# A hybrid decoder layer: squares of the residual rows on VectorE, cross-attention outputs transposed by DMA

### What is the reference?

```python
# x (8, 4096, 1024) f32, mem (8, 256, 1024) f32; rmsnorm = x * rsqrt(mean(x*x) + 1e-6) * gain
h = x
u = rmsnorm(h, norm_mix_pre)
proj = u @ w_in                      # conv inputs, q, three kinds of k and v, gates
y_conv = short_conv_mixer(bg, cg, xin, conv_w)
y_att = nsa_mixer(...)               # compressed, selected and window attention, 8 heads of 64, gated and summed
mixed = concatenate([rmsnorm(y_conv, norm_conv_out), rmsnorm(y_att, norm_attn_out)], axis=-1)
h = h + rmsnorm(mixed @ w_out, norm_mix_post)

hn = rmsnorm(h, norm_x_pre)          # the squares of residual rows, kind "x"
qx = hn @ w_q_x
px = softmax(qx . kx / 16)           # 4 heads of 256, 256 memory tokens
ox = px . vx
h = h + rmsnorm(ox @ w_o_x, norm_x_post)

hn = rmsnorm(h, norm_ffn_pre)        # the squares of residual rows, kind "f"
g, up = split(hn @ w_gate_up, 2)
out = h + rmsnorm((silu(g) * up) @ w_down, norm_ffn_post)
```

### Which lines change?

Five things change together. The sums of squares of the residual rows (kinds "x" and "f", 1024 wide, f32) are made by VectorE in one scalar-tensor-tensor operation with an accumulated output, and a buffer of the residual step takes its products; ScalarE no longer makes them. The transposes of the cross-attention outputs ("ox") are made by DMA, issued by SyncE, straight into the operand of the next product, in place of TensorE transposes with a ScalarE eviction. The input rows of chunk 1 are transposed by TensorE in place of DMA. The angles of the next chunk are placed at the start of the selected branch in place of 0.15 of its length. The places of the dense parts are given by a table of lags.

```diff
@@ -246,7 +246,7 @@
     slc = branch("slc", c)
     ahead = []
     if c + 1 < n:
-        ahead.append((0.15, (0.0, ("angles", c + 1))))
+        ahead.append((0.0, (0.0, ("angles", c + 1))))
         for tt in range(4):
             at = 0.02 + 0.02 * (5 + c) * tt if c < 3 else 0.3 + 0.15 * tt
             ahead += [(at, (0.8, ("sq", "a", c + 1, tt))), (at + 0.05, (0.5, ("unit", "a", c + 1, tt))),
@@ -345,9 +345,7 @@
     return out
-def lag(c):
-
-    return 0.05 + min(0.4, 0.1 * c)
+LAG = [0.0, 0.12, 0.25, 0.36, 0.43, 0.41, 0.45, 0.37, 0.36]
 def merged(n):
@@ -364,7 +362,7 @@
     place(memory_stages(), 0.3, 0.6)
     for c in range(n):
         place(attention_stages(c, n), c, 1.0)
-        place(dense_stages(c), c + 1 + lag(c), 0.97 + lag(c + 1) - lag(c))
+        place(dense_stages(c), c + 1 + LAG[c], 0.97 + LAG[c + 1] - LAG[c])
     return [stage for _, _, stage in sorted(placed)]
@@ -766,7 +764,7 @@
                 pe.wait_ge(*ev.at("mixed", c, 3))
                 pe.wait_ge(*ev.at("bank_read", "turn", "ya", c, tt))
             else:
-                pe.wait_ge(*ev.at("bank_read", "turn", "ox", c, tt))
+                pe.wait_ge(*ev.at("turned", "ox", c, tt))
             mixed_of = lambda k: UTB[:, k, :] if i else MTC[c % 2][:, k, :] if k < 4 else MTA[:, k - 4, :]
             ps = pe_bank(B, "out", i, c, tt, hf) if q == 0 else B.bufs[B.place["out", i, c, tt, hf]]
             w3 = v3(w_of("out", i, c, 2 * hf + q // 2), 4, 512)
@@ -822,7 +820,7 @@
         def tensor_program():
             pe.wait_ge(*ev.at("cast_shift"))
             for stage, *a in order:
-                if stage == "turn" and (a[0] != "a" or a[1] == 0):
+                if stage == "turn" and a[0] != "ox" and (a[0] != "a" or a[1] < 2):
                     pe_turn(*a)
                 elif stage == "hb":
                     pe_hb(*a)
@@ -875,6 +873,8 @@
             squares.append(t)
         def act_unit(kind, c, tt):
+            if kind in ("x", "f"):
+                return
             if kind == "a" and c == 0:
                 act.wait_ge(*ev.at("h", 0, tt))
                 src, n = H[:, tt, :], D
@@ -1060,8 +1060,6 @@
                         act_load(act, use)
                 if stage == "sq":
                     act_unit(*a)
-                elif stage == "turn" and a[0] == "ox":
-                    act_turn_ox(*a[1:])
                 elif stage == "hb":
                     act_hb(*a)
                 elif stage == "sines":
@@ -1213,9 +1211,15 @@
         def sp_turn(kind, c, tt):
             sp.wait_ge(*ev.at("unit", kind, c, tt))
-            if c > 0 and tt == 0:
+            if tt == 0:
                 sp.wait_ge(*ev.at("mm", "conv", c - 1, 3, 2))
             sp.dma_start_transpose(out=UT[:, :, tt * 128:(tt + 1) * 128], in_=UA.of(kind, c, tt)[:, :]).then_inc(*ev.up("ut_tile%d" % tt, "turned", kind, c, tt, by=16))
+
+        def sp_turn_ox(c, tt):
+            sp.wait_ge(*ev.at("ox", c, 3, tt))
+            if tt == 0:
+                sp.wait_ge(*ev.at("mm", "qx", c, 7, 3))
+            sp.dma_start_transpose(out=UTB[:, :, tt * 128:(tt + 1) * 128], in_=OXA[tt][:, :]).then_inc(*ev.up("ox_tile%d" % tt, "turned", "ox", c, tt, by=16))
         def sp_keep(use):
             name, i = slot_at[use]
@@ -1247,7 +1251,9 @@
                     sp_gpost(1)
                     sp_x(4)
                     sp_x(5)
-                if stage == "turn" and a[0] == "a" and a[1] > 0:
+                if stage == "turn" and a[0] == "ox":
+                    sp_turn_ox(*a[1:])
+                if stage == "turn" and a[0] == "a" and a[1] > 1:
                     sp_turn(*a)
                 if stage == "unit" and a[0] == "a" and a[1] > 0 and 4 * a[1] + a[2] + 2 < NT:
                     sp_x(4 * a[1] + a[2] + 2)
@@ -1274,6 +1280,22 @@
             sp.flush()
+        def dve_sq(kind, c, tt):
+            if kind in ("x", "f"):
+                src = XT[tt % 2][:, :] if kind == "a" else H[:, tt, :]
+                col = SUM_COL[kind] + tt
+                dve.wait_ge(*(ev.at("x", c, tt) if kind == "a" else ev.at("res", 0 if kind == "x" else 1, c, tt, 1)))
+                if dve_squares:
+                    dve.wait_ge(*ev.at("sumsq", *dve_squares[-1]))
+                dve_squares.append((kind, c, tt))
+                if posts:
+                    dve.wait_ge(*ev.at("res", *posts[-1]))
+                square = POST[len(posts) % 2][:, :].bitcast(BF16)
+                dve.scalar_tensor_tensor(out=square, in0=src, scalar=1.0, in1=src, op0=ALU.mult, op1=ALU.mult,
+                                         accum_out=SUMS[:, col:col + 1]).then_inc(*ev.up("dve_square", "sumsq", kind, c, tt))
+
+        dve_squares = []
+
         def dve_unit(kind, c, tt):
             t = (kind, c, tt)
             ub, before = (UA if kind in ("a", "ya") else UB).take(*t)
@@ -1287,7 +1309,7 @@
         def dve_gain(kind, c, tt):
             t = (kind, c, tt)
-            if kind == "a" and c > 0:
+            if kind == "a" and c > 1:
                 dve.wait_ge(*ev.at("turned", *t))
                 for k in range(8):
                     u = UT[:, k, tt * 128:(tt + 1) * 128]
@@ -1297,8 +1319,8 @@
             nk, gofs, dst = dict(x=(8, 8, UTB), f=(8, 16, UTB), m=(8, 24, UTB), a=(8, 0, UT), ya=(4, 36, MTA))[kind]
             r = front(tt) if kind == "ya" else B
             pt = r.of("turn", *t)[:, :].bitcast(BF16)
-            if kind == "a":
-                dve.wait_ge(*ev.at("consts"))
+            if kind == "a" and tt == 0:
+                dve.wait_ge(*ev.at("consts") if c == 0 else ev.at("mm", "conv", 0, 3, 2))
             if kind == "ya" and c > 0:
                 dve.wait_ge(*ev.at("mm", "out", 0, c - 1, 3, 1, 3))
             elif kind == "x" and tt == 0:
@@ -1599,6 +1623,8 @@
             for stage, *a in order:
                 if stage == "unit":
                     dve_unit(*a)
+                elif stage == "sq":
+                    dve_sq(*a)
                 elif stage == "gain":
                     dve_gain(*a)
                 elif stage == "angles":
```

### What does the profiler show before the change?

How to read it: one execution, slowest core, us unless ns; L and a number is a source line. 1 busy time by engine, 2 the same in 40 slices (tenths; PEclk the granted TensorE clock), 3 DMA queues, 4 the chain that set the end, 5 groups by cost and what they waited for, 6 DMA issues and landing times.

```text
span 2863.4 us, 47818 instructions; the slowest of 8 cores (2848.0 to 2863.4 us)
## 1 busy us (share of the span) xinstructions
PE 2449.3 (86%) x18080; PEld 1290.0 (45%) x18080; DVE 1470.1 (51%) x3404; ACT 1468.3 (51%) x3077; POOL 276.0 (10%) x634
## 2 busy tenths in 40 slices
PE   3456888968899789988899989999899999999797
PEld 2243344424454345434554445545455455554343
DVE  5365574357643864465544555356453663432542
ACT  1143344324762477336862579616896269951411
POOL 2112011110100110001100001000110000000200
PEclk9787989989999899998999999999999999999999
DMA  7965679962356414452235333454223442134343
GB/s 156 218 110 128 175 157 189 197 202 96 101 140 188 149 56 131 147 179 84 74 112 175 117 109 93 114 177 137 90 69 109 159 140 71 41 111 162 117 142 124
DMA packets 155925, 375.59 MB, mean 131 GB/s; under 512 B 61104, under 2 KB 68144, under 8 KB 155696
## 3 DMA queue, kind: packets, MB, share of 16 engines
q1 hardware_dynamic: 128016, 279.65, 31.1%
q0 software_dynamic: 12560, 37.84, 8.7%
q10 hardware_dynamic: 15120, 55.06, 6.0%
HBM read 346.88 MB, written 48.76 MB: 138 GB/s over the span
## 4 chain that ended last, share of the span: by engine, by line
PE 66%; DVE 16%; ACT 6%; issue 5%; DMA 5%; POOL 1%; SPq 0%; DVEq 0%; ACTq 0%; POOLq 0%
PE psb L147 39%; PE pss L147 16%; PE pso L147 10%; ACT P L155 3%; DVE TH L127 2%; DMA UT<-UA 2%; ACT junk L155 1%; DVE RT L119 1%; DMA WA<-wa 1%; DVE UTBF L119 1%; PE psb L151 1%; DVE OXA L123 1%; DVE RT L123 1%; DVE part L119 1%; DVE H L119 1%
## 5 line engine op out<-in xcount | busy, mean ns | idle before, releaser
L155 ACT ACTIVATE P<-pss 128x512 bf16<-128x512 f32 (+1 forms) x1728 | 878.9, 531 | 361.4 <-PE pss L147 333.9
L147 PE MATMUL psb<-UTBF,WB 128*128 128x512 bf16 (+1 forms) x3392 | 883.3, 382 | 31.5 <-DVE TH L127 14.9
L147 PE MATMUL pss<-QS,KE 128*128 128x512 bf16 (+3 forms) x1152 | 426.7, 372 | 66.3 <-ACT P L155 59.3
L147 PEld LDWEIGHTS psb<-UTBF,WB 128*128 128x128 bf16 x3392 | 306.8, 99 | 303.3 <-DVE TH L127 15.8
L147 PEld LDWEIGHTS pso<-VV,P 128*128 128x128 bf16 x4224 | 275.2, 99 | 219.0 <-DVE part L119 14.2
L147 PE MATMUL psb<-WB,AT 128*128 128x512 bf16 x1408 | 352.8, 382 | 14.9 <-DVE UTBF L115 6.4
L147 PE MATMUL pso<-VV,P 128*128 128x65 bf16 x4224 | 318.4, 195 | 13.5 <-DVE part L119 13.5
L127 DVE SCALAR_TENSOR_TENSOR TH<-TH,psb 128x512 f32<-128x512 f32 x176 | 120.8, 686 | 269.7 <-ACT TH L155 269.6
L147 PE MATMUL pss<-UT,WA 128*128 128x512 bf16 x640 | 166.8, 408 | 56.8 <-DMA WA<-wa 34.4
L155 ACT ACTIVATE TH<-psb 128x512 f32<-128x512 f32 x176 | 104.7, 595 | 200.3 <-PE psb L147 195.6
L147 PEld LDWEIGHTS psb<-WB,AT 128*128 128x128 bf16 x1408 | 130.6, 98 | 158.6 <-DVE UTBF L115 14.3
(11 more groups left out here) (182 smaller groups left out, 3119.7 us busy)
## 6 DMA issues: line engine op xcount, KB each, us to landing
WB<-keep_b SPq DMA_DIRECT2D x322, 512.0 KB, 3.7
WA<-keep_a ACTq DMA_DIRECT2D x105, 512.0 KB, 4.5
WB<-wb POOLq DMA_DIRECT2D x46, 512.0 KB, 8.3
keep_b<-WB SPq DMA_DIRECT2D x46, 512.0 KB, 8.9
H<-x SPq DMA_DIRECT2D x32, 512.0 KB, 6.5
out<-FO SPq DMA_DIRECT2D x32, 512.0 KB, 3.7
XT<-x SPq DMA_DIRECT2D x28, 512.0 KB, 4.5
gpost<-gpost SPq DMA_DIRECT2D x24, 512.0 KB, 6.4
```

What stands on the lines that cost most here:

```text
L147: return self.carry(self.eng.matmul(*a, **k))
L155: return self.carry(self.eng.activation(**k))
```

### What were the times without the change?

| | |
|---|---|
| time, median of 3 executions | 2872.3 us |
| the profiled execution's own time | 2864.45 us |
| its span on the slowest core (core 3) | 2863.4 us |
| spans of the 8 cores | 2848.0 to 2863.4 us |
| granted TensorE clock of the 8 cores, mean | 0.939 to 0.945 of full speed |
| busy: TensorE / VectorE / ScalarE / GpSimd | 2449.3 / 1470.1 / 1468.3 / 276.0 us |
| chain that ended last: TensorE / VectorE / ScalarE / issue / DMA | 66% / 16% / 6% / 5% / 5% |
| TensorE waited for the exponentials of ScalarE (score products) | 87.7 us in 125 waits |
| TensorE busy from 2210 to 2560 us | 333.32 of 350 us |
| TensorE busy from 2560 to 2863 us | 258.08 of 303 us |
| median landing of the DMA transposes of the input rows | 5.4 us |

### Did it help?

The kernel now needs 1.5% less time.

The changed kernel takes 2827.3 us. Against the kernel before, the ratio is 0.985 with a 95% interval of 0.9821 to 0.9878: 43 us less of 2870 us. Some executions have the cores of one die at a lower granted clock and take longer; every comparison and every time given here leaves them out, and where that left two executions of a kernel both are given.

What follows compares the result with a forecast made beforehand. The prediction took TensorE's in-order stream (66% of the chain of waits) to set the end. Its terms, -20 - 17 - 5 + 13 - 5 = -34 us, gave 2838 us from 2872.3 us; range 2805 to 2872 us.

Steps and rivals of the forecast that it cites:

- First term: Preparation of chunk 1: four DMA transposes on the chain, 22 us, go to TensorE with angles ahead; 20 us off.
- Second term: Cross-attention outputs: 32 transposes, 22 us, leave TensorE's stream; DMA landings cost about 3 us in last chunk; 17 us kept.
- Third term: Residual-row squares on VectorE: 5 us gained from shorter waits for exponentials, 13 us lost to the fuller VectorE order.
- Fourth term: New placing of the dense stages: counted as 5 us off.
- The strongest rival: VectorE passes and DMA transposes delay 16 residual steps by 4 us each, 64 us not 13: 2889 us; no separate chance.

### Why was the prediction right, and where its sizes were off?

The forecast was 2838 us, 34 us less, in a range of 2805 to 2872 us. The kernel takes 2827 us, 43 us less: the direction and the range held, and the main terms had the right signs. Their sizes were partly off, and the misses partly cancel in the sum.

The main cause of the gain is the preparation of the next chunk's input rows. The kernel before with only two things changed, the transposes of chunk 1 made by TensorE and the angles placed at the start of the selected branch (which also frees the first input tile, held behind them in the list, in chunks 0 to 2), took 2832 us: 36 us of the 43 us. The changed kernel with only this pair undone took 2857.9 us, 31 us more.

- First term, the preparation of chunk 1, forecast at 20 us: mis-sized, it is worth 31 to 36 us. The forecast saw four DMA transposes on the chain and the angles in front of them, once, in chunk 0. The transposes are worth 13 us by the runs: all of it arises in chunk 0. The edit of the angles is worth 18 us: with only the angles put back, the kernel took 2845 us and lay 3.7 us behind at the end of chunk 0, 17.5 us at the end of chunk 2 and 19.5 us at the end of chunk 7. The step that failed is counting this edit for chunk 0 only. What it costs in the branches behind shows in the trace of chunk 2, in two forms. Eight microseconds of angles stand on VectorE in the middle of the feed-forward, and TensorE waits 2.24 us for a gate pass behind them. And the scaling, transpose and gain of the first input tile, which the list of stages keeps behind the angles, come in one block, so that VectorE waits 4.75 us for the transpose and TensorE another 4.21 us. No run moves one without the other, so their shares of the 18 us are open. The gain in chunk 0 also came with a better clock: from 200 to 300 us the granted clock rose from 0.76 to 0.85.
- Second term, cross-attention outputs transposed by DMA, forecast at 17 us: 13 us (2840.8 us with them put back on TensorE). The 22 us of transposes are about right (20.0 us busy and 3.1 us of waits ahead of them); of the landings the forecast charged 3 us in the last chunk and a little for the rest, but TensorE waits five times, 10 us in all. The landing was said to take 5 us and takes 3.3 us as a median.
- Third term, the squares on VectorE, forecast as 13 us of cost less 5 us of relief, 8 us net: about 6 us, with 2821.1 us when they were put back on ScalarE. The net was near only because both halves were larger than forecast. The waits for exponentials fell by 28 us, not 5, and the waits on VectorE's passes of the dense part rose by 25 us. The relief of ScalarE was real and was given back at once: where the attention of the last chunk ends, the two kernels stand within 1 us of each other. In the last chunk the squares cost 3.1 and 2.7 us, where 4 and 4 were forecast. A pass took 1.22 us plus 0.08 us for the sum, where 1.36 us was forecast.
- Fourth term, the places of the dense parts, forecast at 5 us: 8 us, with intervals that overlap slightly.
- The strongest rival, 64 us of delay by the squares and DMA transposes in all chunks and 2889 us, did not come: outside the last chunk the squares cost nothing net, and the DMA transposes cost less in waits than they save.

Undoing the parts one at a time gives 31 + 13 + 8 - 6 = 46 us, close to the 43 us. Doing the pair alone gives 36 us, which leaves 7 us for the other three together, where one at a time they gave 15 us. The interval of that 36 us is 7 us wide on either side, so whether the parts overlap is not shown.

### What carries over to other kernels?

When several engines walk one list of stages in order, look for a long run of passes on a shared engine that nothing waits for soon (here 8 us of angles) and put it where that engine has slack. Look also at what a list holds back behind it: here the first input tile could not start before the angles, and its scaling, transpose and gain came in one block in which VectorE waited for a DMA. The two together were worth 18 us, more than any of the rearranged work. Check the effect of a place in every chunk in which the stage runs: here 3.7 of 19.5 us arose in the first. Moving work of nearly equal length from one engine to another pays only if what follows on the receiver can wait: here 28 us of fewer waits on ScalarE stood against 25 us of more waits on VectorE.

### What was not expected of the hardware?

A transpose by DMA in the last chunk cost TensorE its clock as well as its time. Before, 32 transposes filled the gap ahead of the output product, and the 32 matmuls behind it took 7.0 us as a mean of eight cores. After, TensorE stood idle for 4.20 us on core 3, and the same 32 matmuls took 8.8 us. With the squares back on ScalarE and the DMA transposes kept they took 9.0 us, with only the transposes put back on TensorE 7.4 us, so the DMA transposes are the cause. The stretches on core 3, before and then after (length, TensorE busy us and matmuls, then the other engines, the granted clock, DMA share and GB/s):

```profile
2702.30:2706.00 3.70, 3.70 (x21) 1.70 (x19) 0.00 (x0) 2.48 (x5) 0.00 (x0) 1.00 0.00 0
```

```profile
2654.00:2658.00 4.00, 4.00 (x12) 1.47 (x11) 0.00 (x0) 0.60 (x2) 0.00 (x0) 0.60 0.79 146
```

TensorE was busy throughout both, with 21 matmuls in 3.7 us at a granted clock of 1.00 and with 12 in 4 us at 0.60, so mostly at 1.2 GHz. The extra 1.8 us is more than the 0.8 us by which the wait for the landing itself exceeds the transposes it replaced.
